# The bias of the dilated heads: turned once ahead of the heads and added on VectorE, with two heads' logits issued together

**Profiler page.** How to read it: one execution, slowest core, us unless ns; L and a number is a source line. 1 busy time by engine, 2 the same in 40 slices (tenths; PEclk the granted TensorE clock), 3 DMA queues, 4 the chain that set the end, 5 groups by cost and what they waited for, 6 DMA issues and landing times.

```text
span 2259.2 us, 23238 instructions
## 1 busy us (share of the span) xinstructions
PE 2150.7 (95%) x9153; PEld 936.4 (41%) x9153; DVE 464.9 (21%) x1031; ACT 350.0 (15%) x527; POOL 33.9 (2%) x56
## 2 busy tenths in 40 slices
PE   8999899999999999999999999999999999999997
PEld 6755433322225465555466433333333333333332
DVE  0224211111112311101043322111222212221112
ACT  1511011111111032211033111111111111111110
POOL 2000000000000000000000000000000000000000
PEclk9999799999999999999999999999999999999998
DMA  9765499999998222324242389999999999999994
GB/s 373 279 259 223 187 428 429 429 428 428 428 428 324 81 106 75 112 88 177 88 187 84 119 351 414 426 429 419 429 428 419 429 428 427 421 427 426 419 429 203
DMA packets 80249, 716.59 MB, mean 317 GB/s; under 512 B 6123, under 2 KB 9440, under 8 KB 39600
## 3 DMA queue, kind: packets, MB, share of 16 engines
q1 hardware_dynamic: 78480, 711.66, 76.2%
q0 software_dynamic: 1728, 4.36, 0.6%
HBM read 714.94 MB, written 1.06 MB: 317 GB/s over the span
## 4 chain that ended last, share of the span: by engine, by line
PE 81%; DMA 13%; ACT 3%; DVE 2%; issue 1%; POOL 0%; ACTq 0%; POOLq 0%; DVEq 0%; SPq 0%
PE bank L798 20%; PE bank L788 18%; DMA ring<-in_w_up 12%; PE bank L431 10%; PE bank L460 3%; PE bank L768 3%; PE bank L805 3%; PE bank L780 3%; PE bank L447 3%; PE bank L508 2%; PE bank L988 2%; PE bank L999 2%; ACT pool L1484 2%; PE bank L419 1%; PE bank L773 1%
## 5 line engine op out<-in xcount | busy, mean ns | idle before, releaser
L788 PE MATMUL bank<-ring,pool 128*64 128x512 f32 x2560 | 595.0, 618 | 24.9 <-DMA ring<-in_w_up 22.2
L798 PE MATMUL bank<-ring,pool 128*64 128x512 f32 x2048 | 446.8, 594 | 0.0
L788 PEld LDWEIGHTS bank<-ring,pool 128*64 128x64 f32 x2560 | 182.4, 142 | 411.6 <-issue 366.9
L798 PEld LDWEIGHTS bank<-ring,pool 128*64 128x64 f32 x2048 | 144.2, 137 | 279.6 <-issue 279.5
L431 PE MATMUL bank<-ring,pool 128*128 128x512 f32 (+2 forms) x512 | 216.0, 583 | 5.2 <-DVE pool L2151 3.8
L431 PEld LDWEIGHTS bank<-ring,pool 128*128 128x128 f32 x512 | 98.2, 193 | 119.6 <-issue 108.7
L1336 ACT ACTIVATE pool<-bank 128x512 f32<-128x512 f32 (+1 forms) x114 | 66.3, 582 | 315.1 <-PE bank L1052 67.9
L1499 ACT ACTIVATE pool<-bank 128x512 f32<-128x512 f32 x48 | 28.7, 597 | 470.5 <-PE bank L788 470.5
L2100 DVE TENSOR_SCALAR pool<-bank 128x512 f32<-128x512 f32 x32 | 22.1, 691 | 384.6 <-PE bank L798 384.6
L2111 DVE COPY junk<-bank 128x256 f32<-128x256 f32 x48 | 20.3, 424 | 390.9 <-PE bank L819 390.9
L805 PE MATMUL bank<-pool,junk 64*128 64x512 f32 x400 | 99.4, 615 | 1.4 <-ACT pool L1499 1.4
(11 more groups left out here) (375 smaller groups left out, 1542.9 us busy)
## 6 DMA issues: line engine op xcount, KB each, us to landing
ring<-in_exp_w_gu SPq DMA_DIRECT2D x128, 2048.0 KB, 13.6
ring<-in_exp_w_down SPq DMA_DIRECT2D x64, 2048.0 KB, 10.0
ring<-in_w_gate SPq DMA_DIRECT2D x32, 2048.0 KB, 23.6
ring<-in_w_up SPq DMA_DIRECT2D x32, 2048.0 KB, 25.6
ring<-in_w_down SPq DMA_DIRECT2D x32, 2048.0 KB, 21.3
ring<-in_w_in SPq DMA_DIRECT2D x22, 2048.0 KB, 8.0
ring<-in_ada_w SPq DMA_DIRECT2D x12, 2048.0 KB, 18.3
ring<-in_w_out SPq DMA_DIRECT2D x4, 2048.0 KB, 7.6
```

The source lines that it names most:

```text
L788: i = mm(dst[half[f], :], chunks[kk], weights[j][:, k, f * 512:(f + 1) * 512], start=(kk == 0), stop=(kk == KC - 1))
L798: i = mm(dst[half[f], :], chunks[2 * j + k], weights[j][:, k, at:at + 512], start=False, stop=(j == 3 and k == 1))
```

**Old kernel.**

- time, median of 3 runs (lowest to highest): 2261.76 us (2260.27 to 2264.07)
- profiled execution, its time / its span: 2261.25 us / 2259.2 us
- TensorE busy in the span: 2150.7 us (95%)
- VectorE / ScalarE busy in the span: 464.9 us (21%) / 350.0 us (15%)
- chain that ended last: TensorE / DMA / VectorE: 81% / 13% / 2%
- first to last start of the heads' first logits matmuls: 125.3 to 171.9 us

**Reference program.**

```
logits = q @ k.T * dh**-0.5                      # per class of tokens
bias   = rel_bias[t5_bucket(max(steps, 0) * dilation)]
logits = where(valid, logits + bias, NEG_INF)
p      = exp(logits - logits.max(-1)); o = (p @ v) / p.sum(-1)
```

**Patch.** The bias table is multiplied by `flip` once for all eight heads, in four matmuls of 512 columns right after the context's transposes; ScalarE writes the turned table back over the stored one. The logits no longer have bias matmuls. VectorE adds the bias from PSUM into one of three buffers `dl_z`, frees the bank, and takes the maxima from there; ScalarE's exponentials read `dl_z`. TensorE issues the logits of two heads together: one head's operands lie in partitions 0 to 63, the other's in 64 to 127. They are issued a pair ahead, and VectorE does the maxima one head ahead of its former place.

```diff
--- before.py
+++ after.py
@@ -45,7 +45,7 @@
     "x2_ready xn_ready lag_ready krT_ready diag_ready x3_00 x3_01 x3_10 m2_shift0 x3_11 m2_shift1 m2_chosen "
     "m2_placed m2_laid m2_table x4_half x4_ready out_half out_ready").split()
 ACT_STAGES = (
-    "ctx_ss silc_ready m1_exp x2_ss decay_log x3_ss00 x3_ss01 x3_ss10 m2_exp0 x3_ss11 m2_exp1 x4_ss0 x4_ss1").split()
+    "ctx_ss silc_ready bias_turned m1_exp x2_ss decay_log x3_ss00 x3_ss01 x3_ss10 m2_exp0 x3_ss11 m2_exp1 x4_ss0 x4_ss1").split()
 
 VEC = {}
 _row = 0
@@ -183,6 +183,7 @@
         ada_rows = misc[:, 256:768]
         SBW = 768
         sb_work = pool[:, 8 * BUF:11 * BUF].rearrange("p (b w c) -> p b w c", b=2, w=4)
+        dl_z = B(10, 1152).rearrange("p (b c) -> p b c", b=3)
         dl_p = B(8, 768).rearrange("p (b c) -> p b c", b=2)
         dl_pT = B(8, 768, 768).rearrange("p (b c) -> p b c", b=2)
         ln1 = B(3).rearrange("p (w d) -> p w d", w=2)
@@ -592,12 +593,15 @@
             in_columns("k_dl", 1)
             pe.wait_ge(*stage("ctxn_ready"))
             transposes("cT", ctx_rows, 4, among=4)
+            pe.wait_ge(S("ld_hankel"), 16)
+            for g in range(4):
+                ps = open_tile(pe, ("flip", g), among=4)
+                filled(mm(ps[:, :], flip, hankel[:, 2 * g:2 * g + 2, :], start=True, stop=True), ("flip", g))
             ada_round(1)
             sb_values(3)
 
 
             pe.wait_ge(S("qk_ready"), 8)
-            pe.wait_ge(S("ld_hankel"), 16)
 
             def context_latent(t):
                 n = UA["ck"]
@@ -669,14 +673,14 @@
                         zeros = zero_rows(m)[0:CAP, :].bitcast(mybir.dt.bfloat16)
                         mm(Y[:, :], zeros[:, 0:P], zeros[:, 0:512], start=True, stop=False, skip_group_check=True)
 
-            def dl_logits(h):
-                lo = HD * (h % 2)
-                q, k = (w[lo:lo + HD, h // 2, :] for w in qk_dl)
-                ps = open_tile(pe, ("L", h), among=4)
-                mm(ps[:, 0:256], q[:, 128:256], k[:, :], start=True, stop=False)
-                mm(ps[:, 0:256], flip, hankel[:, h, :], start=False, stop=True)
-                mm(ps[:, 256:384], q[:, 0:128], k[:, 0:128], start=True, stop=False)
-                filled(mm(ps[:, 256:384], flip, hankel[:, h, 128:256], start=False, stop=True), ("L", h))
+            def dl_logits(hp):
+
+                heads = [(h, open_tile(pe, ("L", h), among=4), *(w[HD * (h % 2):HD * (h % 2 + 1), hp, :] for w in qk_dl))
+                         for h in (2 * hp, 2 * hp + 1)]
+                for h, ps, q, k in heads:
+                    mm(ps[:, 0:256], q[:, 128:256], k[:, :], start=True, stop=True)
+                for h, ps, q, k in heads:
+                    filled(mm(ps[:, 256:384], q[:, 0:128], k[:, 0:128], start=True, stop=True), ("L", h))
 
             def dl_turn(h):
                 pe.wait_ge(S("dl_exp"), 2 * (h + 1))
@@ -723,8 +727,8 @@
                 if h == 8:
                     context_keys(3, 4)
                     context_values(0, 0, 6)
-                if h + 1 < HEADS:
-                    dl_logits(h + 1)
+                if h % 2 == 0 and h + 2 < HEADS:
+                    dl_logits(h // 2 + 1)
                 if h < HEADS:
                     dl_turn(h)
                 if h == 1:
@@ -1410,6 +1414,11 @@
                     i.then_inc(S("ctxT_ready"), 1)
                 act.wait_ge(S("ctxT_ready"), 2 * cp + 2)
                 freed(act.nop(), ("cT", cp))
+            for g in range(4):
+                ps = tile(act, ("flip", g))
+                freed(af(hankel[:, 2 * g:2 * g + 2, :], ps[:, :].rearrange("p (h k) -> p h k", h=2), ACT.Copy), ("flip", g))
+                act.wait_ge(S(f"bank_free{tiles['flip', g][0]}"), tiles["flip", g][1] + 1)
+            act.nop().then_inc(stage("bias_turned")[0], 1)
             ada_out(1)
 
             def context_square(t):
@@ -1445,19 +1454,16 @@
                 if h == 7:
                     context_keys_out(0)
                     context_keys_out(1)
-                ps = tile(act, ("L", h))
                 act.wait_ge(S("dl_max"), h + 1)
                 if h >= 2:
 
                     act.wait_ge(S("dl_pT_ready"), h - 1)
                 if h == 0:
                     tile(act, ("sb_o", 1))
-                af(dl_p[:, h % 2, 0:256], ps[:, 0:256], ACT.Exp, bias=nmx[:, h, 0:1],
+                af(dl_p[:, h % 2, 0:256], dl_z[:, h % 3, 0:256], ACT.Exp, bias=nmx[:, h, 0:1],
                    accum_out=den[:, h, 0:1]).then_inc(S("dl_exp"), 1)
-                af(dl_p[:, h % 2, 256:384], ps[:, 256:384], ACT.Exp, bias=nmx[:, h, 1:2],
+                af(dl_p[:, h % 2, 256:384], dl_z[:, h % 3, 256:384], ACT.Exp, bias=nmx[:, h, 1:2],
                    accum_out=den[:, h, 1:2]).then_inc(S("dl_exp"), 1)
-                act.wait_ge(S("dl_exp"), 2 * h + 2)
-                freed(act.nop(), ("L", h))
             for hp in (2, 3):
                 context_keys_out(hp)
             for t in range(TC):
@@ -1787,9 +1793,17 @@
             den = stat[:, 0:16].rearrange("p (h t) -> p h t", t=2)
 
             def dl_max(h):
+                z = dl_z[:, h % 3, :]
                 ps = tile(dve, ("L", h))
-                v.tensor_reduce(nmx[:, h, 0:1], ps[:, 0:256], AX_X, ALU.max, negate=True)
-                v.tensor_reduce(nmx[:, h, 1:2], ps[:, 256:384], AX_X, ALU.max, negate=True).then_inc(S("dl_max"), 1)
+                if h == 0:
+                    dve.wait_ge(*stage("bias_turned"))
+                if h >= 3:
+                    dve.wait_ge(S("dl_exp"), 2 * (h - 2))
+                tt(z[:, 0:256], ps[:, 0:256], hankel[:, h, :], ALU.add)
+                link(tt(z[:, 256:384], ps[:, 256:384], hankel[:, h, 128:256], ALU.add))
+                freed(dve.nop(), ("L", h))
+                v.tensor_reduce(nmx[:, h, 0:1], z[:, 0:256], AX_X, ALU.max, negate=True)
+                v.tensor_reduce(nmx[:, h, 1:2], z[:, 256:384], AX_X, ALU.max, negate=True).then_inc(S("dl_max"), 1)
 
             def dl_copy(h):
                 ps = tile(dve, ("pT", h))
@@ -1842,9 +1856,10 @@
                 link(v.tensor_copy(x, root[:, at:at + x.shape[1]]))
 
             ckc_ss = stat[:, 46:48]
+            dl_max(0)
             for h in range(HEADS + 1):
-                if h < HEADS:
-                    dl_max(h)
+                if h + 1 < HEADS:
+                    dl_max(h + 1)
                 if h > 0:
                     dl_copy(h - 1)
                 if h == 1:
```

**Estimate beforehand.** TensorE was taken as the bound: flips -4.4, first pair +1.1, middle +2.5, last pair +4.2 make 3.4 us, less 1.5 for the clock, net 1.9. Predicted 2259.9 us, range 2256.5 to 2263.0.

**Outcome.** New time over old: 0.9978, so close to no change.

The changed kernel took 2256.13 us (median of 20 runs, 2253.81 to 2263.24), the kernel before 2262.0 us (20 runs, 2258.27 to 2266.06). The ratio is 0.9978, with a 95% interval of 0.997 to 0.9985: about 5.0 us or 0.22% faster. (The ratio goes by all runs of both kernels; the two medians alone lie 5.9 us apart.) The span of the profiled execution went from 2259.2 to 2253.3 us.

A forecast was written before the change was run, and what follows sets the result against it.

The forecast's parts named there:

- The stretch is bound by TensorE and its microseconds reach the end.: TensorE, 100% busy from 136 to 201 us, sets the pace; a microsecond won there should be one at the end.
- A pair's logits take TensorE about 0.95 us instead of 4.18.: Dilated heads' logits on TensorE: 4.18 us a pair before, about 0.95 after; four pairs save some 13 us.
- Turning the bias table ahead (the flips) costs 4.4 us.: After the context's transposes, four 512-column matmuls cost about 4.4 us, their banks coming free as ScalarE empties the transposes.
- The first pair gains 1.1 us: At the first pair of dilated heads' logits, 1.1 us were to be gained.
- up to the third modulation round 2.5 are gained: VectorE's work from copy 1 to context latents, about 10 us, limits the gain before that round to 2.5 us.
- behind it 4.2: The last pair of heads, behind the third modulation round, was to gain 4.2 us.
- not 6: The third modulation round was to start 2.5 us nearer the end of the dilated values, rather than 6 us nearer.
- The slow clock takes 1.5 us.: TensorE would idle for VectorE nearly 3 us at once; the slower clock after that was charged 1.5 us.
- Its rival, a slow clock that reaches into the third modulation round: Slow clock through much of that round, VectorE hiding the whole middle saving: kernel 2263.5 us; slower was given 8%.

**Why the prediction was right in direction and short in size.**

The main cause, by the runs: logits of two heads issued together, a pair ahead and rid of their bias matmuls spare TensorE some 8.6 us (4 pairs x 3.33 us, less 4.71 for turning the bias table ahead, the flips). Another 1.7 us come back at the value projection, which now runs at full clock (7.11 us instead of 8.78). Some 5.1 us are lost again up to the third modulation round, where TensorE waits for VectorE (once for 2.59 us) and then runs slower for a while: 7.9 us of matmuls went from there (five heads at 2.09 less three pairs at 0.85) and only 2.8 us arrived. That leaves the 5.1 us by which the stretch from the end of the last key projection to the output projection, around the dilated heads, got shorter (78.2 to 73.1 us). It is a gain at all only because VectorE's addition leaves a copy behind, so that the logits' PSUM bank is free before the exponentials. With that release alone moved back behind ScalarE's exponentials, all work unchanged, the stretch took 80.0 us, and the kernel 2264.19 us instead of 2256.13 (ratios 1.0011 and 0.9978, each to the kernel before as it ran beside it). Neither half gained by itself: the pairing alone, with the bias added in PSUM and the bank released by ScalarE, ended 4.5 us slower than the kernel before (ratio 1.002); the bias change alone, logits one head ahead, within noise (1.0004); together they are 5.0 us faster (0.9978). Not tried was the pairing with the bias added in PSUM and a plain copy that frees the bank early, so how much of the gain needs the bias change, beyond the early release, stays open.

The steps of the prediction:

- *The stretch is bound by TensorE and its microseconds reach the end.* Held here: 5.1 us shorter there, 5.0 us by the ratio. With the pairing alone the stretch grew by 2.1 us and the kernel by 4.5, so the two agree only to some 2 us.
- *A pair's logits take TensorE about 0.95 us instead of 4.18.* Measured 0.85.
- *Turning the bias table ahead (the flips) costs 4.4 us.* The flips lengthened that place by 4.71 us. With the flips left out the stretch was only 3.06 us shorter, as the value projection then took 1.64 us more (below).
- *The first pair gains 1.1 us; up to the third modulation round 2.5 are gained, for VectorE becomes the limit there; behind it 4.2.* Measured +1.24, +2.82 and +4.18. TensorE had the one wait of nearly 3 us, 2.59 us. Two figures behind this step were wrong, so that its size came out is in part luck. VectorE's work up to the context's latents was put at about 10 us with three heads' maxima in it, but those items add up to 11.4; in the trace two heads' maxima stood there, and it took 9.5 us (148.63 to 158.14). And the round was to come 2.5 us nearer "not 6", where the prediction's own terms leave 7.7 (13 less 1.1 and 4.2) and the trace 7.9.
- *The slow clock takes 1.5 us.* This term failed, and the clock's net effect had the other sign. The low clock did come after the wait (granted 0.66 from 154 to 158 us), but VectorE's latents, which TensorE needed next, were due only at 158.14 us anyhow, TensorE was through at 158.56, and the following round ran 7.00 us, as before: some 0.5 us by estimate, and it is already in the +2.82. And where the prediction counted nothing, at the value projection behind the flips, the half clock vanished: 7.11 us instead of 8.78, with nearly the same idle time ahead of it (1.28 us against 1.39). Only kernels that turn the table ahead had this.

So the sum 3.4 - 1.5 = 1.9 us should have been 3.5 + 1.7 = 5.2 us, less 0.1 of small differences; nearly all of the gap is that one term. The forecast was 2259.9 us with a range from 2256.5; the median of 2256.13 us lies 0.4 us under it, while the ratio on the 2261.76 us first given for the kernel before makes 2256.8 us, just inside. The forecast put 20% on a gain over 0.2%, and it was 0.22%. Its rival, a slow clock that reaches into the third modulation round, did not come about here, but with the bank released late it did (7.82 us for that round instead of 7.00).

The prediction also rested on something that it did not say: that the banks would come free in time. Its sum took the release by VectorE for granted, and 6.9 us of stretch hang on it. Read without it, the same count of matmuls promised a gain for the pairing alone: 2253.5 us were expected of that kernel, and it took 2266.46 us. The Trainium skill, in "TensorEngine Tiling (Array Packing)", section "Gotcha 1: PSUM Pressure", says that row tiling raises the pressure on PSUM, as different row tiles write to different banks. The trace of the pairing alone agrees: TensorE waited three times for a bank ahead of the third modulation round, 4.65 us in all. The Trainium skill, in "Perfetto Trace Analysis", section "Optimization Strategy", takes a gap that repeats on the engine that should be saturated as a possible sign that buffers are short; the waits of 1.78, 1.31 and 1.46 us, with the release moved behind the exponentials, are such gaps, and they are gone in the changed kernel, which differs in nothing but the release.

**What to carry to other kernels.**

Before an addition is moved from the array to VectorE for the work it saves, look at who holds the PSUM bank afterwards: a copy that frees the bank ahead of the last reader can be worth more than the operations it costs. Look-ahead needs three things together: the producer ahead, a free bank for what it makes, and a consumer whose order doesn't put the newest tile ahead of older work; that all three are needed is argued from three kernels: the pairing without the early release lost 4.5 us against the kernel before, the bias change with VectorE's maxima a head ahead but logits that had only just been issued lost 14.7 (ratio 1.0065), and with the former order it gained nothing. A loss to the slow clock counts only where the engine isn't waiting anyway.

**What the runs showed of the hardware.**

The eight profiles split at the dilated value projection. With the flips ahead (five kernels) its first half took 7.10 to 7.11 us; without them (three kernels) 8.75 to 8.80 us, the granted clock being 0.66 from 115 to 120 us both before the change and with the flips left out, and 1.00 from 120 to 125 us in the changed kernel. TensorE idled 1.28 to 1.39 us just ahead of it in either case, so idle time of this length alone does not settle it; why the flips keep the clock up was not tested.

The third modulation round is the same work in all: 7.00 us before the change, in the changed kernel, with the pairing alone and without flips, but 7.82 (bank released behind the exponentials), 8.22 (additions left out), 8.53 (logits one head ahead) and 9.31 us (logits one head ahead, maxima ahead of the older copy). In those four TensorE ran in small pieces between waits ahead of it, and the granted clock was 0.50 in the last 4 us before the round. In the changed kernel and without flips it was 0.57 there and yet 1.00 from the start of the round; before the change it was 1.00. Waits ahead do not settle it by themselves: the pairing alone had three, 4.65 us, the clock was 1.00 in those 4 us and its round took 7.00. So in four of the seven kernels with waits they came with 0.8 to 2.3 us of slower work behind them; what decides it was not tested.

Two heads' logits whose operands lie in different halves of the partitions took TensorE 0.85 us together (0.63 + 0.22). With the bias change alone, heads one after another, one head's took the same 0.85 us.
